# Loading one block of merge weights ahead of the expert picks, in rows lent by the gather ring

**Profile.** How to read it: one execution, slowest core, us unless ns; L and a number is a source line. 1 busy time by engine, 2 the same in 40 slices (tenths; PEclk the granted TensorE clock), 3 DMA queues, 4 the chain that set the end, 5 groups by cost and what they waited for, 6 DMA issues and landing times.

```text
span 2632.8 us, 37902 instructions
## 1 busy us (share of the span) xinstructions
PE 2036.4 (77%) x11692; PEld 1181.4 (45%) x11692; DVE 1592.3 (60%) x4248; ACT 693.6 (26%) x1687; POOL 783.1 (30%) x831
## 2 busy tenths in 40 slices
PE   7999898887687666666689999988886777665666
PEld 5566786665344222111256667866553342111112
DVE  3444226555767788787535341355657678877785
ACT  2432212331312222222223321133313232222223
POOL 0122003223333344444201220123334334444441
PEclk9999999999899888888899999999998898888888
DMA  7134549999999999999752346499999999999995
GB/s 207 45 92 155 197 160 397 417 403 413 413 419 413 407 408 420 412 410 417 295 150 62 99 137 227 173 398 412 405 419 419 419 412 407 421 415 415 401 420 239
DMA packets 206464, 852.44 MB, mean 324 GB/s; under 512 B 19824, under 2 KB 91008, under 8 KB 124352
## 3 DMA queue, kind: packets, MB, share of 16 engines
q0 software_dynamic: 95280, 677.21, 62.6%
q1 hardware_dynamic: 110992, 172.89, 18.7%
HBM read 843.33 MB, written 6.71 MB: 323 GB/s over the span
## 4 chain that ended last, share of the span: by engine, by line
PE 24%; DMA 22%; issue 16%; PEld 13%; DVE 12%; PEldq 6%; DVEq 3%; ACT 2%; POOL 2%; ACTq 0%; POOLq 0%; SPq 0%
DMA W<-in_peer_uv_dram,IDX 10%; PE ps L728 9%; DMA MIX_RINGS<-in_peer_uv_dram,IDX 8%; PEld ps L792 6%; PEldq L953 5%; PE ps L967 4%; DMA WQKV_E<-in_peer_uv_dram,IDX 4%; PEld ps L951 4%; PE ps L740 3%; DVEq L1365 2%; DVE MIX_RINGS L1517 2%; DVE W L1517 1%; PEld ps L857 1%; PE ps L756 1%; PE ps L774 1%
## 5 line engine op out<-in xcount | busy, mean ns | idle before, releaser
L951 PE MATMUL ps<-MIX_RINGS,GC 64*64 64x512 f32 x3712 | 641.7, 693 | 200.5 <-ACT GC L1169 142.3
L676 POOL DMA_INDIRECT MIX_RINGS<-in_peer_uv_dram,IDX x400 | 433.3, 1083 | 773.7 <-PEq L953 423.7
L951 PE MATMUL ps<-W,GC 64*64 64x512 f32 x1840 | 390.9, 723 | 244.0 <-ACT GC L1169 220.3
L951 PEld LDWEIGHTS ps<-MIX_RINGS,GC 64*64 64x64 f32 x3712 | 181.8, 151 | 513.0 <-issue 512.9
L676 POOL DMA_INDIRECT W<-in_peer_uv_dram,IDX x182 | 194.9, 1071 | 449.4 <-PEq L953 376.6
L1169 ACT ACTIVATE GC<-twins,WV 128x64 f32<-128x64 f32 x640 | 170.9, 336 | 571.0 <-DVEq L1530 515.8
L1517 DVE CUSTOM_DVE_ANT_0 MIX_RINGS<-MIX_RINGS 128x1024 f32<-128x1024 f32 x224 | 268.6, 1223 | 77.6 <-DMA MIX_RINGS<-in_peer_uv_dram,IDX 63.1
L1517 DVE CUSTOM_DVE_ANT_0 MIX_RINGS<-MIX_RINGS,WQKV_E 128x1024 f32<-128x1024 f32 x176 | 213.0, 1225 | 160.0 <-DMA MIX_RINGS<-in_peer_uv_dram,IDX 150.9
L951 PEld LDWEIGHTS ps<-W,GC 64*64 64x64 f32 x1840 | 105.9, 154 | 451.7 <-issue 451.7
L728 PE MATMUL ps<-WQKV_E,HT 128*128 128x384 f32 x768 | 252.8, 486 | 0.7 <-issue 0.7
L1163 ACT ACTIVATE GV<-AV 128x4 f32<-128x4 f32 x160 | 32.9, 205 | 697.3 <-DVEq L1518 631.1
(11 more groups left out here) (262 smaller groups left out, 2760.3 us busy)
## 6 DMA issues: line engine op xcount, KB each, us to landing
W<-in_merge_w_dram SPq DMA_DIRECT2D x40, 1024.0 KB, 4.9
W<-in_merge_w_dram SPq DMA_DIRECT2D x60, 512.0 KB
WQKV_E<-in_w_in_dram SPq DMA_DIRECT2D x48, 512.0 KB, 6.6
W<-in_query_w_dram SPq DMA_DIRECT2D x16, 1024.0 KB
W<-in_w_in_dram SPq DMA_DIRECT2D x12, 1024.0 KB, 8.7
W<-in_query_w_dram SPq DMA_DIRECT2D x20, 512.0 KB
W<-in_out_w_dram SPq DMA_DIRECT2D x8, 1024.0 KB
MIX_RINGS<-in_peer_uv_dram,IDX POOLq DMA_INDIRECT x400
```

Of the source, the lines that this page charges most:

```text
L676: pool.indirect_dma_start(UV[r], None, table, bass.IndirectOffsetOnAxis(IDX[:, n % 2, j:j + 1], 0))\
L951: pe.matmul(ps[o:o + CHUNK, n:n + 512], w[r, :], v[r, d * 512:(d + 1) * 512], start=False, stop=False, skip_group_check=True)
```

**Old kernel.**

| | before |
|---|---|
| median of 3 runs | 2628.82 us (2627.34 to 2630.54) |
| profiled execution, its own time | 2634.45 us |
| its span in the profile | 2632.8 us |
| TensorE (PE) busy | 77% |
| VectorE (DVE) busy | 60% |
| GpSimd (POOL) busy | 30% |
| gathers and other software DMA, share of 16 engines | 62.6% |
| DMA mean over the span | 324 GB/s |

**Computes.**

```python
# three gates, three branch projections, one sum, one output projection
m = g[:, :, 0] * (ya @ proj_a) + g[:, :, 1] * (yb @ proj_b) + g[:, :, 2] * (yc @ proj_c)
x = x + m @ w_out
# experts: 8 heads x 16 rows of u and v for every token, by index
act = gelu(einsum('nd,nhkd->nhk', xb, u[ib]))
out = einsum('nhk,nhkd->nd', gate * act, v[ib])
```

**Patch.** The five weight pieces of the third block (chunks 4 and 5) are loaded into halves of ring rows 0, 1 and 4, as soon as the first tile's output projection has read each of those rows, and so ahead of the picks. The slots' halves take the pieces from the fourth block on. The ring begins with rows 2, 3, 5, 6, 7, 8 and 9; rows 0, 1 and 4 join at picks 12, 13 and 14 (counted from 0), once the sixth chunk (number 5) is done.

```diff
-JOIN = [0] * 10 + [84, 160]
+JOIN = [12, 13, 0, 0, 14, 0, 0, 0, 0, 0, 84, 160]
...
+        EARLY = [two(x)[:, k].rearrange("p (c n) -> p c n", c=KC) for x in (MIX[:, 1, :], MIX[:, 2, :], UVX)
+                 for k in range(2)][0:5]
...
-        half_in = [landing(f"half_in{i}", KC - KEPT) for i in range(5)]
+        half_in = [landing(f"half_in{i}", KC - KEPT - 1) for i in range(5)]
+        early_in = [landing(f"early_in{i}", 1) for i in range(5)]
...
+                for i in range(5):
+                    if i % 2 == 0:
+                        sp.wait_ge(*xa_ps.at(l, i // 2 + 1))
+                        sp.nop(nofuse=True)
+                    sp.dma_start(EARLY[i].rearrange("p c n -> p (c n)"), merge_w[l, i, BLOCK_OF[KEPT]])\
+                        .then_inc(early_in[i].sem, 16)
...
-                        if dc == KEPT:
+                        if dc == KEPT + 1:
...
-                    if 2 * KEPT <= s + AHEAD + 1 < CHUNKS:
+                    if 2 * KEPT + 2 <= s + AHEAD + 1 < CHUNKS:
                         chunk_weights(s + AHEAD + 1)
...
+                        if r in (0, 1, 4):
+                            pool.wait_ge(*cb_ps.at(l, 2 * KEPT + 2))
                         if r in (8, 9):
                             pool.wait_ge(*cb_ps.at(l, 2 * KEPT))
...
-                    pe.wait_ge(*half_in[i].at(l, dc - KEPT + 1))
+                    if dc == KEPT:
+
+                        pe.wait_ge(*early_in[i].at(l, 1))
+                        return EARLY[i]
+                    pe.wait_ge(*half_in[i].at(l, dc - KEPT))
                     return WH[i]
```

**Outcome.** Run time went up by 1.8%.

| | before | after |
|---|---|---|
| median | 2628.08 us (2626.76 to 2630.54, 4 runs) | 2675.93 us (2674.46 to 2679.45, 4 runs) |
| profiled execution, its own time | 2634.45 us | 2674.68 us |
| its span | 2632.8 us | 2673.0 us |

The change is 47.9 us slower: ratio 1.0183, 95% interval 1.0165 to 1.0201.

What follows compares the result with a forecast made beforehand. The prediction took DMA to bound the span behind the merge's first tile. Per layer it summed 13 + 9 - 6 = 16 us lost, twice, so 32 us: likeliest 2660 us, range 2640 to 2677 us.

Steps and rivals of the forecast that it cites:

- The premise that DMA holds the stretch: Behind the merge's first tile, from 400 us on, DMA is full at 414 to 417 GB/s; early idle is paid at the end.
- First gap: Before the fourth chunk ends: five rows and one query block, about 14 us, against a 27 us stretch; 13 us idle per layer.
- Second gap: Between 421 and 456 us, the thirteenth row waiting for the sixth chunk: 8 to 10 us of DMA idle per layer.
- a few us late: The sixth chunk, which starts at 445.71 us before, runs slightly late and ends near 455 us.
- Gain: Five 512 KB blocks, 2.62 MB, moved into the idle 370 to 385 us take 6.3 us per layer off the full stretch.
- The rival of the forecast: Smaller ring costs nothing as later picks have slack; only two 6.3 us gains remain, 2616 us; faster by over 0.2%: 0.09.

**Why the prediction was right, and which terms were mis-sized.**

The cause of the slowdown is the smaller ring, which leaves DMA idle early in the expert picks. The kernel before with nothing changed but the ring, which begins with seven rows in place of ten, took 2681.1 us, 52.9 us more than the 2628.18 us of the kernel before beside it, while the whole change costs 47.9 us. So the direction and the mechanism of the forecast held: 2660 us was forecast, slower with a chance of 0.86, and 2675.93 us measured. The loss came out half as large again, 47.9 us for a forecast 32, and that the median stayed 1 us inside the range of 2640 to 2677 us is in part luck.

In what follows a gather is the transfer of one pick, 1.05 MB into one ring row, and a chunk is one of the 16 parts of the merge that TensorE does between the picks; the ends of the fourth and the sixth chunk hand rows to the ring.

- **The premise that DMA holds the stretch, so that an idle DMA microsecond early in the picks is paid at the end.** It held. In slices 7 to 18 of both pages, the rest of the first layer's picks, DMA moves 403 to 420 GB/s, and the lag is not made up. From 400 to 470 us the first layer's idle time grows by 26.4 us (27.5 less 1.1), and the five weight pieces that moved ahead take back an estimated 6.3 us (2.62 MB at 417 GB/s), which leaves 20.1 us. The second layer's first gather goes out 19.3 us later (1720.16 against 1700.85 us), and over both layers the two profiled executions differ by 40.2 us.
- **First gap, forecast 13 us, because five gathers and one query block are all that is out until the fourth chunk ends.** 11.7 us measured, from 400 to 430 us. Five gathers are out by 400 us, DMA has moved them by 410 us, and the sixth goes out at 419.81 us, behind the fourth chunk. When the two ring rows that wait for this chunk were handed over two chunks sooner (in a kernel that gives the fourth chunk other weights for two products), the time fell by 7.7 us. The next gather then waited for the first experts until 422.03 us, and 9.6 us of the gap stayed.
- **Second gap, forecast 8 to 10 us.** This is the term that was mis-sized: 15.8 us, from 440 to 470 us. The forecast's own figures, a stretch from 421 to 456 us with 24 us of transfers, would have left 11. The rest comes from the sixth chunk, which the thirteenth gather waits for. The forecast put it "a few us late", ending near 455 us; it began 10.0 us late, at 455.74 in place of 445.71 us, and the gather went out behind it at 463.68 us. By the chain of waits the delay feeds itself: a late row delays the dots on VectorE, the dots delay VectorE's part of an earlier chunk, that part holds back TensorE's next chunk (8.29 us idle before the fifth, 4.29 before the sixth), and the end of a chunk is what hands over the next rows. The forecast did not follow the delay round this loop. No run cut the loop by itself.
- **A part of that gap comes from the order of GpSimd's queue.** Three later gathers (picks 15 to 17) had rows free from about 449 us on, but they stood behind the wait of the thirteenth. With the late rows joining at picks 12, 16 and 17 in place of 12, 13 and 14, and the first of them handed over one chunk sooner, the time fell by 20.7 us to 2655.21 us, with the same early loads, and the gap from 440 to 470 us shrank from 15.8 to 6.7 us. That run changed both the order and the earlier row, so their shares are not separated. In the Trainium skill, the page "DMA: Bandwidth & Descriptors" (section "Anatomy of one DMA — SWDGE (gpsimd) path") says that a semaphore wait before a DMA is served by the sequencer that issues it, not by the DMA engines. The trace agrees: GpSimd shows a wait of 15.06 us ahead of that gather.
- **Gain, forecast 6.3 us a layer for the 2.62 MB taken out of the full stretch.** In the forecast's own sum the term fits, since the first gap was reckoned with these weights already gone. It is not what the early loads are worth beside the same ring: there they gave some 5 us over two layers (2681.1 less 2675.93 us), because without them the weights fill part of the first gap. The same shows with the whole ring. With ten rows and the five weight pieces not loaded at all, the kernel took 2622.84 us, 2.7 us a layer less: DMA runs dry near 416 us, the next gather waits for the fourth chunk until 420 us, and the idle time grows by 4.0 us. The rival of the forecast, 2616 us for a ring whose size does not matter, was thus not to be had even with the ring whole.
- **What stays open.** The medians differ by 47.9 us and the profiled executions by 40.2 us; the profiled execution of before was 6.4 us above its median. The traces account for the 40, and no trace was taken of a run at the median of before. For the same reason the 4.0 us of the kernel without the third block's weights are read from its windows alone: its profiled execution lies 11.6 us below that of before, its median only 5.3.

**What to carry to other kernels.**

A gap in DMA just ahead of a full stretch is worth filling only with space that the stretch does not need: here 2.62 MB a layer moved early was worth about 5 us over two layers, hardly clear of the noise, and the three ring rows that it borrowed cost about 50. Before shrinking a ring, count what can be issued until its next row comes free (here 2.5 us a gather, by 1.05 MB at 417 GB/s), and follow that release to its end; where it waits for work that itself waits for the rows, the delay can come back at the next release. And where an in-order queue issues the gathers, put the rows that come late at the place in the order where they are already free.

**What the runs showed that was not expected.**

TensorE lost clock in the new waits, and the late chunks took longer still. The windows view of the kernel after, the wait and the fifth chunk behind it (the column ahead of DMA's share is the granted clock, as a share of full speed):

```profile
426.00:434.00 8.00, 0.00 (x0) 0.00 (x0) 3.92 (x8) 0.20 (x1) 1.40 (x1) 0.67 1.01 415
434.00:442.00 8.00, 7.83 (x34) 7.86 (x35) 4.64 (x15) 3.96 (x7) 0.00 (x0) 0.69 1.02 422
```

and the same chunk in the kernel before:

```profile
428.00:436.00 8.00, 7.59 (x47) 7.59 (x48) 2.47 (x4) 2.48 (x3) 0.63 (x1) 1.00 1.00 416
```

The same 32 matmuls took 7.80 us after an idle time of 8.29 us, and 5.46 us before, at full clock. The mean of 0.69 lies between the two levels, 1.2 and 2.4 GHz, so a part of the chunk ran at the lower one. That the weights of this chunk now come out of ring rows is not the reason: with the smaller ring alone, where they lie in the slots, the same matmuls took 7.85 us after an idle time of 8.77 us.

```profile
436.16 7.85 PE L794 MATMUL ps<-HT,W 128*128 128x192 f32 x32 [8.77 <-DVE SG L1558]
```

The sixth and seventh chunk began with 4.52 and 7.11 us in place of 2.84 and 5.37. That is some 6 us over three chunks of one layer, 4 of them in the fifth and sixth, on the path to the rows that the sixth hands over. The kernel before had a smaller case of it: its fourth chunk began with 4.88 us after an idle time of 4.67 us, where the same 16 matmuls of its sixth took 2.84.

The Trainium skill states in "TensorE: Matmul & The Clock Gate" (section "What's actually happening") that the throttled state is the default, and that activity releases it. The trace agrees: 0.67 in the wait and 0.69 in the chunk behind it, against 1.00 where there was no such wait.
